# The last 64 tokens' experts gathered instead of computed densely, and another instruction for the dot

### Which function is being tuned?

```python
def block(tb):
    q = (tb @ w_pq).reshape(PEER_BLOCK, PEER_HEADS, 2, PEER_HALF)
    s = jnp.einsum('thcd,ckd->thck', q, sub_keys).astype(jnp.float32)
    s_top, i_top = lax.top_k(s, PEER_TOPK)
    ...
    best_s, pos = lax.top_k(cand_s, PEER_TOPK)
    idx = jnp.take_along_axis(cand_i, pos, axis=-1)
    gate = jax.nn.softmax(best_s, axis=-1).astype(tb.dtype)
    act = jax.nn.gelu(jnp.einsum('thkd,td->thk', peer_u[idx], tb), approximate=False)
    return jnp.einsum('thk,thkd->td', gate * act, peer_v[idx])
```

### What does the change do?

Tokens 1,024 to 1,087 leave the dense side, which becomes 640 tokens in two chunks of 320. They become a half tile on the gathered side: tokens fill partitions 0 to 63 and again 64 to 127, so that one gather carries two picks of each token and 64 gathers carry all 128. The two halves are added by matmuls at the end. A turn has 14 gathered picks instead of 12. The dot becomes a `scalar_tensor_tensor` that sums what it writes. In `route` the dense loop has five whole tiles instead of five and a half, and five searches instead of four come before it.

```diff
-DTOK = T - GTOK
-DCHUNKS = [(0, 384), (384, 320)]
+DTOK = T - GTOK - BLOCK
+DCHUNKS = [(0, 320), (320, 320)]
+TAIL_PICKS = PICKS // 2
...
+                def sum_tail_picks():
+                    pe.wait_ge(idx_ready.sem, idx_ready.at(GT))
+                    for half in range(2):
+                        to = slice(BLOCK * half, BLOCK * half + BLOCK)
+                        a = TAIL_PICKS * half
+                        for x in range(2):
+                            pe.wait_ge(terms_ready.sem, terms_ready.at(x + 1, GT))
+                            for n in range(TK):
+                                nc.tensor.matmul(bank[4][to, 0:TAIL_PICKS], (wide_ident[:, 0:BLOCK], const["ident"][:, 0:BLOCK])[x],
+                                                 terms[x][:, P * n + a:P * n + a + TAIL_PICKS],
+                                                 start=(x == 0 and n == 0), stop=(x == 1 and n == TK - 1))
...
+                for k in range(KT):
+                    for half in (0, BLOCK):
+                        to = bank[2 * GT + k // 4][half:half + BLOCK, P * (k % 4):P * (k % 4) + P]
+                        nc.tensor.matmul(to, tail[0][:, k, :].bitcast(F32), const["ident"][:, :], start=True, stop=False)
+                        mm = nc.tensor.matmul(to, tail[1][:, k, :].bitcast(F32), const["ident"][:, :], start=False, stop=True)
...
-    R = GT * PICKS
+    R = GT * PICKS + TAIL_PICKS
...
-                        if 2 * s % 4 != 3:
-                            gather_step(OPS * turn + 3 * (2 * s // 4) + 2 * s % 4)
+                        gather_step(OPS * turn + 7 * (2 * s // 8) + 2 * s % 8)
...
-                    nc.vector.tensor_tensor_reduce(u, u, xg[:, g, :], 1.0, 0.0, ALU.mult, ALU.add, dots[:, r:r + 1]).then_inc(dotted.sem, 1)
+                    nc.vector.scalar_tensor_tensor(u, u, 1.0, xg[:, g, :], ALU.mult, ALU.mult, dots[:, r:r + 1]).then_inc(dotted.sem, 1)
...
+                    nc.vector.tensor_tensor(hd[:, k, DTOK:], hd[:, k, DTOK:], bank[k][:, GTOK:GTOK + BLOCK], ALU.add)
```

More of the change, by code:

```diff
@@ L2246, in route @@
     ROWS = P // PICK
-    LAST_ROWS = SAMPLE // PICK
     HALF_ROWS = BLOCK // PICK
-    LAST = NC - 1
-    DENSE = LAST - GT
+    TAIL = NC - 1
+    PICKED = GT + 1
+    LAST = DTOK // P - 1
     with Phase(nc) as ctx:
@@ L2278, in route @@
         terms_ready, picked = signal("key_terms_ready", 2), signal("gates_picked")
+        tail_picked = signal("tail_gates_picked")
         summed, idx_ready = signal("indices_summed"), signal("indices_ready")
@@ L2295, in _, with store @@
                 sp.dma_start(wide_ident[:, :], d["ident_wide"]).then_inc(once.sem, 16)
-                def store(i, rows):
-                    for r in range(rows // HALF_ROWS):
+                def store(i):
+                    for r in range(ROWS // HALF_ROWS):
                         sp.wait_ge(gout.sem, i * ROWS + (r + 1) * HALF_ROWS + 1)
@@ L2301, in store @@
                                      G[r][:, :, :].rearrange("i (j x) n -> i j (x n)", x=2)).then_inc(stored[r].sem, 16)
[L2302 to L2306, removed]
+                with sp.Fori(0, LAST) as i:
+                    store(i)
+                store(LAST)
+                for r in range(P // BLOCK):
+                    sp.wait_ge(stored[r].sem, stored[r].at(1, LAST))
             @block.tensor
@@ L2319, in sum_picks @@
                     mm.then_inc(summed.sem, 1)
+                def sum_tail_picks():
[9 more added lines that the diff above has]
+                                                 start=(x == 0 and n == 0), stop=(x == 1 and n == TK - 1))
+                    pe.wait_ge(tail_picked.sem, 1)
+                    for half in range(2):
+                        to = slice(BLOCK * half, BLOCK * half + BLOCK)
+                        a = TAIL_PICKS * half
+                        mm = nc.tensor.matmul(bank[4][to, P:P + TAIL_PICKS], const["ident"][:, 0:BLOCK], gate[:, a:a + TAIL_PICKS],
+                                              start=True, stop=True)
+                    mm.then_inc(summed.sem, 1)
                 def turn_picks(i):
                     for x in range(2):
-                        pe.wait_ge(terms_ready.sem, terms_ready.at(x + 1, i + GT))
+                        pe.wait_ge(terms_ready.sem, terms_ready.at(x + 1, i + PICKED))
                         for n in range(TK):
@@ L2329, in turn_picks, with products @@
                     nc.tensor.transpose(bank[4][:, 0:P], gate[:, :], const["ident"][:, :]).then_inc(turned.sem, 1)
-                def products(i, rows):
-                    for w in range(rows):
+                def products(i):
+                    for w in range(ROWS):
                         pe.wait_ge(weighted.sem, weighted.at(w + 1, i))
@@ L2340, in _ @@
                     sum_picks(i)
-                pe.wait_ge(idx_ready.sem, idx_ready.at(GT))
-                with pe.Fori(0, DENSE) as i:
+                sum_tail_picks()
+                pe.wait_ge(idx_ready.sem, idx_ready.at(PICKED))
+                with pe.Fori(0, LAST + 1) as i:
                     turn_picks(i)
-                    products(i, ROWS)
-                turn_picks(DENSE)
-                products(DENSE, LAST_ROWS)
+                    products(i)
             @block.scalar
@@ L2361, in take_picks, with take_gates @@
                     nc.scalar.activation(gateT[:, :], bank[4][:, 0:P], ACT.Copy).then_inc(gateT_ready.sem, 1)
-                def take_gates(i, rows):
-                    for w in range(rows):
+                def take_gates(i):
+                    for w in range(ROWS):
                         r, at = w // HALF_ROWS, PICK * (w % HALF_ROWS)
@@ L2370, in take_gates, with weight @@
                                              BANKS[w % 3][:, :].rearrange("p (n j) -> p n j", j=NK), ACT.Copy).then_inc(gout.sem, 1)
-                for i in range(GT + 1):
+                for i in range(PICKED + 1):
                     exp(i)
-                with act.Fori(0, DENSE) as i:
+                with act.Fori(0, LAST) as i:
                     take_picks(i)
[L2375 to L2378, removed]
+                    exp(i + (PICKED + 1))
+                    take_gates(i)
+                take_picks(LAST)
+                take_gates(LAST)
             @block.gpsimd
             def _(pool):
-                def weight(i, rows):
+                def weight(i):
                     pool.wait_ge(gateT_ready.sem, gateT_ready.at(1, i))
-                    for w in range(rows):
+                    for w in range(ROWS):
                         pool.wait_ge(onehots.sem, onehots.at(w + 1, i))
@@ L2388, in weight @@
                                                 gateT[:, at][:, :, None].to_broadcast([P, PICK, NK]), ALU.mult).then_inc(weighted.sem, 1)
-                with pool.Fori(0, DENSE) as i:
-                    weight(i, ROWS)
-                weight(DENSE, LAST_ROWS)
+                with pool.Fori(0, LAST + 1) as i:
+                    weight(i)
             @block.vector
@@ L2411, in top16, with search_sums @@
                     [nc.vector.max_index(index(n)[:, 8:16], at(n)[:, 8:16], left(n)) for n in range(rows)][-1].then_inc(found.sem, 1)
-                def search_sums(i, gates_to, terms_used):
+                def search_sums(i, tile, gates_to, terms_used):
                     vec.n = 0
-                    halves = of_tile(top, i).rearrange("p (h c) k -> p h c k", c=2)
+                    halves = of_tile(top, tile).rearrange("p (h c) k -> p h c k", c=2)
                     first, second = halves[:, :, 0, :], halves[:, :, 1, :]
@@ L2431, in search_sums @@
                     nc.vector.tensor_scalar(code[:, 1, :], code[:, 2, :], 2, None, ALU.logical_shift_right)
-                    nc.vector.tensor_copy(ixf[:, :, :], of_tile(ix, i))
+                    nc.vector.tensor_copy(ixf[:, :, :], of_tile(ix, tile))
                     then(nc.vector.tensor_copy(total[:, :], best[:, :, 0]), vec, i)
@@ L2470, in take_indices, with take_tail, make_onehots @@
                     nc.vector.tensor_copy(idx[:, i, :], bank[4][:, 0:P]).then_inc(idx_ready.sem, 1)
-                def make_onehots(i, rows):
+                def take_tail():
+                    v.wait_ge(summed.sem, summed.at(PICKED))
+                    nc.vector.tensor_copy(gate_of[:, GT, 0:TAIL_PICKS], bank[4][:, P:P + TAIL_PICKS])
+                    nc.vector.tensor_copy(idx[:, GT, 0:TAIL_PICKS], bank[4][:, 0:TAIL_PICKS]).then_inc(idx_ready.sem, 1)
+                def make_onehots(i):
                     v.wait_ge(gateT_ready.sem, gateT_ready.at(1, i))
-                    for w in range(rows):
+                    for w in range(ROWS):
                         v.wait_ge(gmm.sem, gmm.at(w + 1, i))
@@ L2480, in _, with queries @@
                 v.wait_ge(once.sem, once.at(2))
[L2481 to L2493, removed]
+                search_sums(0, 0, gate_of[:, 0, :], [])
+                for i in range(1, GT):
```

(69 more changed lines are left out.)

### What does the profiler show before the change?

The page is one execution under the profiler, slowest core; times in us unless marked ns, Lnnn a source line. Parts: engine busy times, 40 slices in busy tenths (PEclk is TensorE's granted clock), DMA queues, the critical chain, the costliest instruction groups (busy, mean ns, idle before and its releaser), DMA issues. The chain is left out here.

```text
span 5047.2 us, 74579 instructions
## 1 busy us (share of the span) xinstructions
PE 4459.3 (88%) x28093; PEld 4264.0 (84%) x28093; DVE 3165.6 (63%) x6526; ACT 1560.4 (31%) x2997; POOL 1860.2 (37%) x1043
## 2 busy tenths in 40 slices
PE   7899999986886998799857779999999999999996
PEld 4888888886776998499747779999999999999996
DVE  3455555554666332236799957777777777777776
ACT  2333333332332221122226533323333333333332
POOL 0222222211221320131025545555555555555552
PEclk9899999988998999899978889999999999999998
DMA  4111111112322313221005578888788878878885
GB/s 149 53 40 40 40 40 40 40 28 68 81 70 66 149 55 136 93 70 42 15 15 152 159 258 292 289 287 291 280 290 288 292 278 286 291 282 286 284 290 186
DMA packets 296749, 806.48 MB, mean 160 GB/s; under 512 B 26111, under 2 KB 165807, under 8 KB 244399
## 3 DMA queue, kind: packets, MB, share of 16 engines
q1 hardware_dynamic: 222766, 354.19, 22.3%
q0 software_dynamic: 55296, 402.68, 22.0%
q10 hardware_dynamic: 18432, 46.15, 2.6%
HBM read 720.17 MB, written 82.77 MB: 159 GB/s over the span
## 5 line engine op out<-in xcount | busy, mean ns | idle before, releaser
L127 PE MATMUL psum_banks<-f_dense_hi,exp_u_hi 128*128 128x384 f32 (+1 forms) x2048 | 669.8, 327 | 73.5 <-POOL exp_u_lo L2791 55.6
L2800 POOL DMA_INDIRECT residual<-in_peer_rows,pick_index x384 | 498.1, 1297 | 589.0 <-DVE psum_banks L3012 529.9
L127 PE MATMUL psum_banks<-exp_hidden_hi,exp_v_hi 128*128 128x384 f32 (+1 forms) x2048 | 662.4, 323 | 4.3 <-issue 2.8
L129 PE MATMUL psum_banks<-f_dense_hi,exp_u_lo 128*128 128x384 f32 (+1 forms) x2048 | 665.9, 325 | 0.0
L128 PE MATMUL psum_banks<-f_dense_lo,exp_u_hi 128*128 128x384 f32 (+1 forms) x2048 | 665.2, 325 | 0.0
L129 PE MATMUL psum_banks<-exp_hidden_hi,exp_v_lo 128*128 128x384 f32 (+1 forms) x2048 | 662.5, 324 | 0.0
L3000 DVE CUSTOM_DVE_ANT_0 residual<-residual,f_rows 128x1024 f32<-128x1024 f32 x384 | 620.9, 1617 | 64.5 <-DMA residual<-in_peer_rows,pick_index 63.7
L128 PE MATMUL psum_banks<-exp_hidden_lo,exp_v_hi 128*128 128x384 f32 (+1 forms) x2048 | 661.2, 323 | 0.0
L3012 DVE SCALAR_TENSOR_TENSOR psum_banks<-residual,exp_coefs,psum_banks 128x1024 f32<-128x1024 f32 x381 | 487.7, 1280 | 0.0
L127 PEld LDWEIGHTS psum_banks<-f_dense_hi,exp_u_hi 128*128 128x128 f32 x2048 | 389.2, 190 | 83.9 <-issue 36.9
L2791 POOL TENSOR_TENSOR exp_v_lo<-exp_stage,exp_v_hi 128x1024 fp32r<-128x1024 f32 x128 | 323.4, 2527 | 262.6 <-ACT exp_v_hi L2898 262.0
(11 more groups left out here) (482 smaller groups left out, 10026.4 us busy)
## 6 DMA issues: line engine op xcount, KB each, us to landing
exp_stage<-in_peer_u SPq DMA_DIRECT2D x128, 512.0 KB, 5.6
exp_stage<-in_peer_v SPq DMA_DIRECT2D x128, 512.0 KB, 4.2
expert_gates<-route_gates SPq DMA_DIRECT2D x11, 4096.0 KB, 15.9
exp_gates<-expert_gates ACTq DMA_DIRECT2D x64, 384.0 KB, 4.7
exp_gates<-expert_gates ACTq DMA_DIRECT2D x64, 320.0 KB, 6.8
dn_w<-in_w_dn SPq DMA_DIRECT2D x32, 512.0 KB, 3.7
ssd_w<-in_w_ssm SPq DMA_DIRECT2D x20, 512.0 KB, 4.8
ssd_row_decay<-gate_rows SPq DMA_DIRECT2D x16, 576.0 KB, 13.8
```

Source lines behind the costliest of these rows:

```text
L127: nc.tensor.matmul(out, w[0], x[0], start=start, stop=False)
L129: return nc.tensor.matmul(out, w[1], x[0], start=False, stop=stop)
L2800: nc.gpsimd.indirect_dma_start(slot[:, n % SLOTS, :, :].rearrange("p x n -> p (x n)"), None, d["peer_rows"], bass.IndirectOffsetOnAxis(ap= ...
```

### How long did it take before?

| what | value |
|---|---|
| time, median of 3 | 5039.47 us (5034.86 to 5046.4) |
| profiled execution | 5048.99 us, span 5047.2 us |
| busy over the span | TensorE 88%, VectorE 63%, ScalarE 31%, GpSimd 37% |
| gathers (q0) over the span | 402.68 MB of 806.48 MB moved |
| 2900 to 4900 us | 569.35 MB moved, mean 285 GB/s; granted clock 0.99 to 1.00 from 3000 to 4900 us |
| a gather, issue to landing | 8.0 us median |
| one dot, GpSimd idle / in a subtraction when it began | 1.22 us / 2.67 us (at 3541.05 and 3547.47 us) |

### Faster or slower?

The edit cost 1.1% of the run time.

The changed kernel takes 5096.89 us (median of 4 runs, 5084.65 to 5107.15) against 5039.09 us: a ratio of 1.0112, 95% interval 1.0087 to 1.0138. It is about 57 us slower, a small loss, but the interval lies clear of 1.

What follows compares the result with a forecast made beforehand. The prediction took TensorE to bound the expert stage: 5,040 - 178 (matmuls) - 20 (route) + 10 (tail) = about 4,850 us. With 60 to 90 us given back as waits it forecast 4,930 us, range 4,865 to 5,010 us.

Steps and rivals of the forecast that it cites:

- TensorE is the nearest bound, 6,144 matmuls x 0.029 us = 178 us: Expert stage: TensorE busy 487.65 of 500 us; 320 instead of 384 columns in half the matmuls saves about 178 us.
- Route loses about 20 us, the tail adds about 10: Route stage drops 16 rows of one-hots at about 1.2 us each; turning the tail in and out adds about 10 us.
- If the new form is not stretched, VectorE's sum is nearly level: Expert stage: 448 new dots at 1.3 us cost what 384 cost before, if not stretched by meeting GpSimd subtractions.
- 60 to 90 us of TensorE's gain given back: Expert stage: 64 more gathers in a shorter stage return 60 to 90 us of the gain as waits.
- the gather queue's wait for a free slot: Gather queue, four slots: a pick gets 4.2 us instead of 5.3 us, which eats into this wait.
- DMA at a share of about 0.95: Expert stage: 569 MB at 0.81 becomes about 632 MB, in 1,870 us a share of about 0.95.
- The strongest way to the other side: Expert stage: stretched dots, late gathers and VectorE holding up TensorE make it 2,100 us, total about 5,080 us; slower 0.08.

### Why was the prediction wrong?

**The main cause.** The change takes work from TensorE, where little of it showed in the time, and gives more work and more data to the gathered side, where they did. The smaller dense side alone made the kernel 50 us faster (4980.74 against 5031.0 us), of which the expert stage gave only about 24; the 64 gathers with their dots and sums then cost about 113 us. With two of the 14 picks of a turn thinned to 64 columns of VectorE's work 36 us came back, with their gathers thinned to 256 bytes a token 41 us, with both 88 us. So it is both together: more work in VectorE's fixed order, and more data to gather. TensorE's wait for VectorE rose from 18.8 to 130.6 us in 1,900 us, and had been 62.4 us with the smaller dense side alone. How the data cost time was not settled: VectorE's wait for gathers was as long without the added gathers (105.1 us) as with them (102.1 us).

**"TensorE is the nearest bound, 6,144 matmuls x 0.029 us = 178 us": this is the step that failed.** It counted all of the time saved on TensorE as time saved by the kernel. The size of a matmul's saving was nearly right: at the full clock matmuls of 320 columns started 147 ns apart and those of 384 columns mostly 173 ns, so 26 ns x 192 are 5 us a turn and 160 us in all (the sum took 27 to 31 ns from their durations). But with the smaller dense side alone the stage became only about 24 us shorter. A busy share of 98% did not mean that TensorE alone set the pace. Its matmuls needed 61.4 us (192 of each form) of a turn of 63.6 us before, and 56.4 us of a turn of 62.9 us with the smaller dense side: a second limit lay within about 1 us of the turn, and the sum had no term for it. It shows in the kernel before, where TensorE stood still in 24 turns before the next turn's first u row, waiting for that row's low part from GpSimd, 25.1 us in all; the longest time:

```profile
3684.83 0.68 PE L127 MATMUL psum_banks<-f_dense_hi,exp_u_hi 128*128 128x384 f32 x1 [3.13 <-POOL exp_u_lo L2791]
```

With the smaller dense side alone these waits grew to 65.1 us. The part of a turn from VectorE's first low part to its first sum (the u half, in which the u products are made) took 36.0 us with 704 dense tokens and 36.0 us with 640, of which the 192 u products need 30.7 and 28.2 us. Which link in the round of weight load, ScalarE's copy, GpSimd's subtraction and VectorE's low part holds it at 36 us was not settled: with GpSimd's old order in the first part of a turn the kernel became slower (ratio 1.0188), with gathers of half the bytes this half was still 36.4 us. With the smaller dense side alone VectorE's dots also became longer (1845 ns on average against 1620 ns), and how much of the gain that took is open too.

**"Route loses about 20 us, the tail adds about 10": the first was right, the second too much.** The route stage lasted 415.1 us before and 395.8 us after. The stage in which the tail is turned in lasted 278.3 and 278.2 us, and behind the last added pick some 2 us were added (11.8 and 13.4 us to the next stage).

**"If the new form is not stretched, VectorE's sum is nearly level": the condition did not hold.** The dot lasts 1522 ns on average, not 1300. (At 1300 ns, 448 dots and 64 more sums of 1.28 us would still have been 38 us more than 384 dots of 1631 ns.) The new form waits for GpSimd's subtraction as the old one did. In the changed kernel a dot that began at 3623.43 us lasted 3.02 us, and a subtraction ran from 3622.95 to 3625.36 us; two subtractions on GpSimd, then a sum and the dot on VectorE, from timelines of it (start us, duration us):

```profile
3614.58 2.42 POOL L2828 TENSOR_TENSOR exp_v_lo<-exp_stage,exp_v_hi 128x1024 fp32r<-128x1024 f32 x1 [0.73 <-ACT exp_v_hi L2940]
...
3622.95 2.41 POOL L2828 TENSOR_TENSOR exp_v_lo<-exp_stage,exp_v_hi 128x1024 fp32r<-128x1024 f32 x1
```

```profile
3615.26 1.28 DVE L3054 SCALAR_TENSOR_TENSOR psum_banks<-residual,psum_banks 128x1024 f32<-128x1024 f32 x1
...
3623.43 3.02 DVE L3042 SCALAR_TENSOR_TENSOR residual<-residual,f_rows 128x1024 f32<-128x1024 f32 x1
```

The sum at 3615.26 us, the same kind of instruction with one operand in PSUM, ran its 1.28 us during the other subtraction (3614.58 to 3617.00 us), and the mean of all sums is 1279 ns. So here the place of the operands decides, not the instruction. The Trainium skill says so in "SBUF — State Buffer", section "Who interferes with whom": a VectorE instruction with two SBUF inputs contends with a GpSimd instruction that reads SBUF, and the later one is blocked for the whole of the other; the trace agrees: the dot ended 1.09 us after the subtraction did, and lasted 3.02 us against 1.22 us for a dot that meets none. The new dot alone in the kernel before gave a ratio of 0.9985, so it is neither the loss nor a gain.

**"60 to 90 us of TensorE's gain given back": mis-sized, and taken from a gain that was not there.** The added picks cost 113 us. They did not eat into the gather queue's wait for a free slot either, as the prediction had it: that was 497.1 us before and 501.5 us after, from 2900 to 4900 us. "DMA at a share of about 0.95" did not come: it is 0.86, as the stage grew. Even so the data cost time. A gather takes 8.0 us to land before and after; halving all gathers (5.4 us) took VectorE's wait for them from 102.1 to 4.3 us and the ratio to 0.9836.

**A cost that the sum left out is TensorE's clock.** In the changed kernel TensorE waited 2.27 us for a sum, and 0.76 us after it went on it started matmuls 0.27 us apart instead of 0.147 us (timeline of TensorE, then windows: length, busy us by engine, granted clock, DMA share, GB/s):

```profile
3574.83 0.41 PE L128 MATMUL psum_banks<-exp_hidden_hi,exp_v_hi 128*128 128x320 f32 x1 [2.27 <-DVE residual_dense L3036]
...
3575.59 0.47 PE L129 MATMUL psum_banks<-exp_hidden_lo,exp_v_hi 128*128 128x320 f32 x1
3575.86 0.47 PE L130 MATMUL psum_banks<-exp_hidden_hi,exp_v_lo 128*128 128x320 f32 x1
3576.13 0.47 PE L128 MATMUL psum_banks<-exp_hidden_hi,exp_v_hi 128*128 128x320 f32 x1
```

```profile
3575.60:3578.50 2.90, 2.90 (x12) 2.90 (x12) 2.90 (x6) 1.45 (x3) 0.71 (x1) 0.50 0.97 342
3579.00:3584.00 5.00, 5.00 (x36) 5.00 (x36) 5.00 (x10) 0.99 (x4) 4.08 (x2) 1.00 0.97 334
```

The granted clock was 0.50 (1.2 GHz) in that stretch and 1.00 (2.4 GHz) after it. Added up over 3000 to 4900 us, the starts that came further apart than 147 ns (173 ns for 384 columns) with no wait between them cost about 27 us before and 82 us after. So slow matmuls took about 55 us more of TensorE's time, about half of what the new waits for VectorE took (130.6 - 18.8 = 112 us). How much of it made the stage longer is not shown.

**The strongest way to the other side was named, and came near in time but only in part in its mechanism.** It said that the new dot is stretched as much or more, that gathers come late and that VectorE holds up the gates and sums that TensorE waits for, 5,080 us; measured were 5096.89 us. VectorE did hold up the sums (62.1 us of TensorE's waits against 1.2). But the dot was stretched less on average (1522 against 1631 ns), a gather landed after 8.0 us as before though VectorE waited longer for it (102.1 us in all against 61.3), and the DMA share was 0.86 and not 0.9, so that the time came so near is in part luck. It had a chance of 0.08, beside a sum that counted TensorE's 178 us in full.

### What carries over to other kernels?

A busy share near 1 on one engine is no proof that shortening its instructions shortens the stage by as much: look at what it waits for at the edges of a turn, add up what the next limit would need, and try the smaller work alone before paying for it elsewhere. In a loop where several engines work in a fixed order, price a new item by what it adds to the engine that the others wait for, here VectorE, and by its data; the added picks cost 113 us / 64 = 1.8 us each although VectorE was busy only three quarters of the time and the DMA share was 0.86. When comparing two traces stage by stage, take the stages that the change does not touch first: here they differed by 10 us, and by 21 us between two executions of the same code. A new instruction form does not end a conflict over operands that stay where they are.

### What did the runs show of the hardware?

- The u half of a turn took 36.0 us with 704 and with 640 dense tokens (matmuls of 147 and 173 ns, or of 147 ns alone); the time saved came back in large part as waits of TensorE (44 us before, 137 us with the smaller dense side alone, 193 us after the change, from 3000 to 4900 us) and as a lower granted clock (0.99, 0.98 and 0.96).
- Thinning work by about 4.4 us of VectorE's time a turn and thinning gathers by about 2 MB a turn were worth about the same (36 and 41 us), and added up (88 us).
- Matmuls of 320 columns started 147 ns apart at a granted clock of 1.00 and 267 ns apart at 0.50; at 1.00 those of 384 columns mostly 173 ns.
- A dot with both operands in SBUF lasted 1.22 us alone and 3.02 us where it began during a GpSimd subtraction; the old form and the new were stretched alike (means of 1620 and 1611 ns in the same kernel). A sum with one operand in PSUM kept its 1.28 us.
